# Issuing the first three tap matrices of a pass ahead of the output weights

## The diff under test

GpSimd's order of issue is changed, and nothing else. In passes 1 to 3 the three first taps are issued within the recurrence, once the last chunk's keys are transposed; the loads of `ro` (at dense unit 20) and `gatea` come after them. In pass 0 they go in front of the second `ro` load, behind the same wait as before.

```diff
@@ wkv(p), in pool_program
                 if step == "D":
                     for stage, i in behind.get(ci, ()):
                         load(stage, p, i)
+                if step == "T" and ci == 7 and p > 0:
+                    q.wait_ge(*on("pe.tok", "KB", p, 7))
+                    for kc in range(3):
+                        taps(p, kc)
@@ rwkv(p), in pool_program
             wkv(p)
             if p == 0:
                 samples()
+                q.wait_ge(*on("pe.sS", KC - 1, 1))
+                for kc in range(3):
+                    taps(p, kc)
                 load("ro", p, 1)
             load("gatea", p, 0)
             if p == 0:
-                q.wait_ge(*on("pe.sS", KC - 1, 1))
                 for s in range(4):
                     G.dma_start(out=hist[s][0:120, :], ...)
-            q.wait_ge(*on("pe.tok", "KB", p, 7))
-            for kc in range(3):
-                taps(p, kc)
```

## The computation

```python
h = _rms_norm(x, pre_mix_g)
proj = h @ w_in
u = u_val * jax.nn.sigmoid(u_gate)                      # GLU, 1024 channels
ext = jnp.concatenate([conv_buf, u], axis=1)
c = lax.conv_general_dilated(ext, conv_w[:, None, :], (1,), 'VALID',
        feature_group_count=D_CONV) + conv_b            # causal, depthwise, width 31
o_a = jax.nn.silu(_layer_norm(c, ln_g, ln_b)) @ w_conv_out
y, s_new = _wkv_scan(r, decay, k, v, kk, a, wkv)        # RWKV-7 recurrence
o_b = ((group_norm(y) + bonus) * g) @ w_rwkv_out
m = (gate_a * o_a + gate_b * o_b) @ w_out
x = x + _rms_norm(m, post_mix_g)
x = x + _rms_norm(jnp.square(jax.nn.relu(_rms_norm(x) @ w_ff_up)) @ w_ff_down)
```

## Baseline

| | |
|---|---|
| time, median of 3 runs (us) | 2260.15 |
| time of the profiled execution (us) | 2263.22 |
| span of its slowest core, core 4 (us) | 2262.2 |
| spans of the 8 cores (us) | 2224.9 to 2262.2 |
| TensorE (PE) busy | 1729.9 us, 76% |
| ScalarE (ACT), VectorE (DVE), GpSimd (POOL) busy | 45%, 44%, 22% |
| chain that ended last: PE, issue, DMA | 56%, 11%, 6% |
| tap loads (`SH<-taps`): count, size, median from issue to landing | 32, 512 KB, 7.7 us |
| shifted copies (`SH<-xu`): the same | 64, 135.5 KB, 6.7 us |
| wide weights into the ring (`wball<-w_wide`): the same | 56, 1024 KB, 9.4 us |

### Profiler output for the unedited kernel

One profiled execution on the slowest core, in us unless ns is written; L12 is line 12 of the kernel. 1 busy time (PEld: TensorE's weight loads), 2 busy tenths in 40 slices (PEclk: granted clock), 3 DMA queues, 4 the chain that ended last, 5 costly groups with the idle time before them and its releaser, 6 DMA issues.

```text
span 2262.2 us, 54232 instructions; the slowest of 8 cores (2224.9 to 2262.2 us)
## 1 busy us (share of the span) xinstructions
PE 1729.9 (76%) x21400; PEld 927.0 (41%) x21400; DVE 991.7 (44%) x1485; ACT 1010.5 (45%) x2134; POOL 487.1 (22%) x579
## 2 busy tenths in 40 slices
PE   2857775587899667768799767868799767749698
PEld 1336642343443245533344345523344345524343
DVE  2685424234422854334432854334432854315331
ACT  3856523343425734443435744443434745425331
POOL 1441141014000521123110521123110521111300
PEclk9879887699899978989899878989799979979899
DMA  5440268367684423367696423266696333265685
GB/s 115 72 70 4 41 128 172 68 163 138 134 148 115 76 41 59 56 117 139 133 176 145 76 51 59 54 119 132 133 176 140 63 58 59 40 128 120 126 143 118
DMA packets 89702, 232.04 MB, mean 103 GB/s; under 512 B 40112, under 2 KB 54448, under 8 KB 74063
## 3 DMA queue, kind: packets, MB, share of 16 engines
q0 software_dynamic: 33840, 171.39, 43.7%
q1 hardware_dynamic: 55615, 57.18, 8.7%
HBM read 375.26 MB, written 15.27 MB: 173 GB/s over the span
## 4 chain that ended last, share of the span: by engine, by line
PE 56%; DVE 13%; ACT 12%; issue 11%; DMA 6%; POOL 1%; SPq 1%; DVEq 0%; ACTq 0%; POOLq 0%
PE psall L472 18%; PE psall L835 11%; PE psall L859 10%; PE psall L551 2%; PE psall L793 2%; PE psall L571 2%; PE psall L522 2%; DMA wball<-w_wide 2%; PE psall L818 1%; DVE SH L1507 1%; DMA xu<-x_p 1%; DMA SH<-SH 1%; ACT SH L903 1%; PE psall L535 1%; DVE SH L1312 1%
## 5 line engine op out<-in xcount | busy, mean ns | idle before, releaser
L472 PE MATMUL psall<-hT,wball 128*128 128x512 bf16 (+2 forms) x2320 | 487.1, 366 | 11.7 <-ACT SH L969 6.0
L472 PEld LDWEIGHTS psall<-hT,wball 128*128 128x128 bf16 x2320 | 203.0, 103 | 252.8 <-issue 73.5
L835 PE MATMUL psall<-SH 128*128 128x512 bf16 (+1 forms) x1280 | 239.9, 350 | 5.4 <-ACT SH L1189 5.4
L859 PE MATMUL psall<-SH 128*128 128x512 bf16 (+1 forms) x1088 | 237.5, 379 | 0.0
L1351 DVE TENSOR_TENSOR SH<-psall,SH 128x512 bf16<-128x512 f32 x161 | 106.8, 688 | 221.0 <-ACT SH L986 201.6
L835 PEld LDWEIGHTS psall<-SH 128*128 128x128 bf16 x1280 | 109.8, 100 | 131.0 <-issue 17.7
L859 PEld LDWEIGHTS psall<-SH 128*128 128x128 bf16 (+1 forms) x1088 | 106.0, 99 | 130.1 <-issue 5.9
L793 PE MATMUL psall<-SH 128*64 128x512 bf16 x1024 | 127.5, 405 | 36.4 <-DMA SH<-xu 21.7
L1515 DVE TENSOR_TENSOR SH<-psall,SH 128x512 bf16<-128x512 f32 (+1 forms) x160 | 91.8, 595 | 132.4 <-ACT SH L1202 132.4
L1202 ACT ACTIVATE SH<-psall 128x512 f32<-128x512 f32 (+1 forms) x160 | 80.1, 521 | 141.3 <-PE psall L835 139.3
L989 ACT CAST SH<-psall 128x512 bf16<-128x512 f32 x161 | 95.6, 601 | 69.4 <-PE psall L551 69.4
(11 more groups left out here) (220 smaller groups left out, 3127.5 us busy)
## 6 DMA issues: line engine op xcount, KB each, us to landing
SH<-w_wide POOLq DMA_DIRECT2D x64, 1024.0 KB, 10.2
wball<-w_wide POOLq DMA_DIRECT2D x56, 1024.0 KB, 9.4
wball<-w_narrow POOLq DMA_DIRECT2D x52, 512.0 KB, 10.5
SH<-taps POOLq DMA_DIRECT2D x32, 512.0 KB, 7.7
xu<-x_p SPq DMA_DIRECT2D x24, 512.0 KB, 7.5
SH<-xu SPq DMA_DIRECT2D x64, 135.5 KB, 6.7
gain<-gains SPq DMA_DIRECT2D x16, 512.0 KB, 6.4
y_p<-SH SPq DMA_DIRECT2D x16, 512.0 KB, 2.7
```

Source lines behind the costliest of these rows:

```text
L472: m = P.matmul(psb[bs[si]][:, 0:c1 - c0], lhsT=w[:, k, oc * 128:(oc + 1) * 128], rhs=rhs[:, k, c0:c1], start=(k == 0), stop=(k == nk - 1))
L835: m = P.matmul(psb[k][:, 0:c1 - c0], lhsT=w[:, kc, oc * 128:(oc + 1) * 128], rhs=h2T[:, kc, c0:c1], start=(kc == 0), stop=(kc == KC - 1))
L859: m = P.matmul(psb[ks[b]][0:r, :], lhsT=aT[:, fg * 8 + f, b * 128:b * 128 + r], rhs=w[:, f, :], start=(fg == 0 and f == 0), stop=(fg == 3 ...
```

## Expected

The prediction took TensorE as the chain's engine, idle before the convolution while waiting for taps or, in pass 3, shifted copies. Gains of 7.4 + 7.4 + 5, about 20 us, gave 2240 us, range 2230 to 2252.

## Measured

The edit saved 1.0% of the run time.

The kernel went from 2257.19 us to 2232.69 us (medians of 12 runs each). The ratio is 0.990, with a 95% interval of 0.9875 to 0.9925, so 17 to 28 us were saved. Ratios are taken over undisturbed executions (nine of each kernel's twelve, with medians of 2252.35 and 2229.97 us); the medians above are over all of them. The profiled execution took 2234.91 us, with a span of 2233.8 us on core 5, its slowest; the spans of the 8 cores are 2209.6 to 2233.8 us. TensorE's, VectorE's and ScalarE's programs are the same as before, instruction by instruction.

What follows compares the result with a forecast made beforehand.

Steps and rivals of the forecast that it cites:

- Passes 1 and 2, 7.4 us each from the wait for taps: Before the convolution of passes 1 and 2: with taps in place it starts near 967.3 instead of 974.72 in pass 1; 7.4 us each.
- The shifted copies would be there in time: Copies the convolution also needs, issued from 944.17 on in pass 1, expected in time despite sharing transfers with taps and output weights.
- Pass 3, an estimate of 5 us (3 to 7) from copies that no longer share with taps: Before pass 3's convolution: the awaited copy, under way 10.3 us against a 6.7 us median, takes 3 to 7 us less, say 5.
- Pass 0, nothing: In pass 0 the group of tap loads merely trades places with one weight load, so no gain.
- The other side, copies held up until nothing is gained: Early taps hold up shifted copies in all passes: no gain, a few us lost in pass 3, 2265 us; no separate chance given.

## Review

### Why the prediction was right

The main cause of the gain is that TensorE no longer stands before the convolution waiting for the first three tap matrices, which used to be requested only after the recurrence and now land before it ends (2.6 us before its end in pass 1, where they had landed 20.2 us after). From the recurrence's end to the convolution, a mean of the 8 cores, it took 15.0, 15.4 and 27.0 us in passes 1 to 3 and takes 6.0, 6.1 and 20.3 us. With the loads left out altogether it took 4.6, 4.6 and 19.4 us. The kernel took 0.990 of the time of before with the change (0.9875 to 0.9925) and 0.9873 without the loads (0.9798 to 0.9949).

- **Passes 1 and 2, 7.4 us each from the wait for taps.** The wait is gone as said. The 7.4 us came from one core; as a mean of the 8 cores the wait was 8.7 and 8.1 us. The convolution starts 9.0 and 9.4 us earlier. The three tap issues (1.59 us) had also kept GpSimd from the casts that the group norm's first product needs, and these now begin 1.6 and 1.2 us earlier, a term the prediction left out; in pass 1, 1.3 us of new waiting for copies stand against it. Some is given back in the convolution's own stretch, 2.1 us in pass 1 and 0.2 us in pass 2, so the net is 7.0 and 9.1 us.
- **The shifted copies would be there in time.** This was too hopeful. Taps, output weights and copies share one set of transfer engines, and the first copies now land 5.0 and 3.4 us after the recurrence instead of at 0.5 and -0.2, the second ones at 21.3 and 16.5 us instead of 2.4 and 1.6. On core 5 that is a wait of 2.43 us ahead of the convolution of pass 1 and one of 6.22 us inside that of pass 2. It cost little because the group norm's first product ends at about the time the first copies land (it ends 4.7 and 6.1 us after the recurrence), and only the third of the convolution's eight steps needs a copy of the second group. With the output weights issued after the recurrence, the copies landed before its end (-2.3 and -3.2 us); since they also landed in time (0.5 and -0.2 us) with the weights and without early taps, it is both loads in one stretch that hold them up. Moving the weights gained nothing: the convolution's own stretch grew to 47.8 and 45.7 us, with waits for later taps and copies inside it.
- **Pass 3, an estimate of 5 us (3 to 7) from copies that no longer share with taps.** The copies land 6.8 us earlier, and the convolution starts 6.8 us earlier. With pass 3 alone put back, its copies landed at 26.8 us after the recurrence, as before, and with no taps at all at 19.1 us. So it is the taps' doing, and the size holds; but the way is only in part the one forecast. The prediction counted on less time under way, and of that there is 1.8 us (9.6 to 7.8 us for the copy waited for). The other 5.0 us lie ahead of it: the fourth copy was issued 17.2 us after the recurrence and is now issued at 12.2, mostly because SyncE needed 7.2 us from the first issue to the fourth with the taps in the same stretch and needs 3.1 us without them. The prediction had no such term, so that its 5 us came so near is partly luck. The convolution's stretch in pass 3 is 1.5 us longer than before, also (1.3 us) with the order of pass 3 put back; that part isn't due to this order, and is not explained.
- **Pass 0, nothing.** It gained about 2 us: its convolution starts 2.0 to 2.6 us earlier in the four kernels with the new order of pass 0, and 0.5 us earlier in the one without. The likely reason is again the tap issues (1.64 us) that left the place in front of the casts; no run took them away in pass 0 alone.
- **The other side, copies held up until nothing is gained.** The mechanism is real, as the landing times show, but its size is a few us where the taps' wait was 7.4, and in pass 3, which it was said to make slower, the copies are issued too late to meet the early taps at all.

The sum forecast was about 20 us; the two stretches about the convolution give 23.0 us and the timed runs 17 to 28. It comes near also because terms that it left out have both signs: GpSimd's issues, the tap wait of the other cores and pass 0 add to the gain, the late copies and the longer convolution in pass 3 take from it. The forecast of 2240 us was counted from 2260.15 us, and over twelve runs the kernel before took 2257.19 us: that is 3 of the 7 us by which the forecast was too high. What "in front of the output weights" adds isn't measurable: with the taps as early but behind these weights, the kernel took 0.9888 of the time of before (0.9859 to 0.9916).

The Trainium skill says in "DMA: Bandwidth & Descriptors", section "Issuing engines are not separate DMA queues", that transfers started by different engines run on the same 16 DMA engines and interleave. The traces agree: copies that SyncE issues landed 15 to 19 us later in passes 1 and 2 (the second groups) when GpSimd put three loads more into that stretch, and in pass 3, when it took them out, the awaited copy was under way 1.8 us less.

### What to carry to other kernels

A load whose buffer comes free in the midst of a stage should be issued there, not at the end of that stage's program on the issuing engine; look for a wait on a transfer whose issue stands behind unrelated work. Before moving it, list what else is in flight in the new stretch and which of it is waited for next, because a crowded stretch only passes the wait on to the next transfer. The load's place among its neighbours can matter far less than starting before the stage ends. For a transfer that is waited for, look at when it was issued, too, and not only at how long it was under way: in pass 3 the issue made 5.0 of the 6.8 us.

### What the runs showed of the hardware

While large loads are queued, small copies go through slowly. In pass 1 the second group of 135.5 KB copies, issued about 12 to 10 us before the recurrence's end, landed 21.3 us after it in the kernel after, 2.4 us after it before, and 0.1 us before it with the output weights issued later. The issue itself can be slowed: in pass 3, with three tap loads issued just before, SyncE's issuing instructions for the first two copies took 2.3 and 3.7 us (means of the 8 cores), and 0.8 and 1.0 us with the taps issued early. The windows of core 5 after (us, then busy us and count of PE, PEld, DVE, ACT, POOL, granted clock, DMA share, GB/s) show the transfer engines busy all the time from the recurrence's end to the convolution, in pass 1 and in pass 2:

```profile
953.20:960.20 7.00, 0.41 (x5) 0.13 (x4) 2.07 (x3) 1.60 (x3) 3.37 (x5) 0.83 1.01 184
...
1450.60:1456.70 6.10, 0.59 (x5) 0.11 (x2) 1.38 (x2) 0.72 (x2) 2.80 (x4) 0.68 1.03 176
```

A share of 1.0 at 176 to 184 GB/s is thus what these transfers come to here. In the same stretches TensorE is idle but for the group norm's first product, and its granted clock is 0.83 and 0.68 as a mean of the stretch, between its two levels.
